# A decoder trunk on one core: PSUM reads, then weight splits, then the rest in every mixer step, and three output chunks by halves of k

## The diff under test

post is cut in two on both engines. first(j) keeps the reads of PSUM and what follows from them at once (gates, merges, residuals, attention), later(j) gets the rest (short convolutions, scans, pooling, scores, hidden state, norms). A step is now first, split, later. In MIX the first gc chunk moves up between the two wp chunks, and HIDDEN_T, which is defined as the place of that chunk, moves with it, from 29 to 28. project_two, which multiplied wo 0 and wo 1 by halves of k (all of the first halves, then the second ones), becomes project_three and takes in wo 2.

```diff
-MIX += [("gb", 0), ("gb", 1), ("pw", 0), ("gb", 2), ("gb", 3)] + [("wp", i) for i in range(2)]
-MIX += [("gc", i) for i in range(4)] + [("wm", i) for i in range(4)]
+MIX += [("gb", 0), ("gb", 1), ("pw", 0), ("gb", 2), ("gb", 3), ("wp", 0), ("gc", 0), ("wp", 1)]
+MIX += [("gc", i) for i in range(1, 4)] + [("wm", i) for i in range(4)]
...
 # ScalarE
-            def post(layer, j):
-
+            def first(layer, j):
                 kind, i = MIX[j]
                 if j in QK_NO:
                     qk_input(layer, QK_NO[j])
...
+                if kind == "wc":
+                    for q in (2 * i, 2 * i + 1):
+                        merged_hi(layer, q)
...
+            def later(layer, j):
+                kind, i = MIX[j]
                 if j == GATE_ROWS:
                     forget_rows(layer)
...
                 if j == HIDDEN_STD + 1:
                     act.wait_ge(hid_rst.sem, hid_rst.at(layer, 1))
                     for n in range(8):
                         ins = act.activation(q_t[:, n, :], q_t[:, n, :], ACT.Copy, scale=small[:, RST + n:RST + n + 1])
...
                 for c in range(SPL + layer, N_MIX + SPL):
-                    post(layer, c - SPL)
+                    first(layer, c - SPL)
                     if c < N_MIX:
                         split(layer, c, chunk_len(c))
+                    later(layer, c - SPL)
...
 # VectorE
+            def first(layer, j):
...
+                if kind == "wp":
+                    merge(layer, j, 2 * i, 2)
+                if kind == "wm":
+                    merge(layer, j, 4 + i, 1)
+                if kind == "wc":
+                    merge_conv(layer, j, i)
+                if WO0 <= j < XK0:
+                    residual(layer, j, j - WO0, h_mix)
...
+            def later(layer, j):
...
                 if j == HIDDEN_STD + 1:
                     dve.wait_ge(hid_std.sem, hid_std.at(layer, 1))
                     dve.reciprocal(small[:, RST:RST + 8], small[:, STD:STD + 8]).then_inc(hid_rst.sem, 1)
-                if kind == "wp":
-                    merge(layer, j, 2 * i, 2)
...
                 for c in range(SPL + layer, N_MIX + SPL):
-                    post(layer, c - SPL)
+                    first(layer, c - SPL)
                     if c < N_MIX:
                         split(layer, c, chunk_len(c))
+                    later(layer, c - SPL)
                     conv31(layer, c - SPL)
...
 # TensorE
-            def project_two(layer, c, xh, xl, ready):
+            def project_three(layer, c, xh, xl, ready):
 
                 for part in range(2):
-                    for j in (c, c + 1):
+                    for j in (c, c + 1, c + 2):
                         if part == 0:
                             pe.wait_ge(lo_done.sem, lo_done.at(layer, j + 1))
                             take_banks(layer, ("chunk", j))
...
                     if i == 0:
-                        project_two(layer, c, a_hi, a_lo, y_lo)
-                    elif i > 1:
+                        project_three(layer, c, a_hi, a_lo, y_lo)
+                    elif i > 2:
                         project(layer, c, a_hi, a_lo)
```

More of the change, by code:

```diff
@@ L817, in post @@
                     act.activation(flat(k_t[:, 2 * i:2 * i + 2, :]), bank(("chunk", j))[:, :], ACT.Copy).then_inc(xk_done.sem, 1)
+                if kind == "wc":
+                    for q in (2 * i, 2 * i + 1):
+                        merged_hi(layer, q)
+                if XQ0 + 1 <= j < XQ0 + 1 + HEADS:
+                    x_exp(layer, j - XQ0 - 1)
+                if XQ0 + 2 <= j < XQ0 + 2 + HEADS:
+                    x_copy(layer, j - XQ0 - 2)
+                for hd in X_OUT_AFTER.get(j, ()):
+                    x_out_hi(layer, hd)
+                if XO0 <= j < N_MIX:
+                    if layer and j == XO0:
+                        act.activation(warm, eps[:, 0:1], ACT.Sqrt)
+                    act.wait_ge(h_att.sem, h_att.at(layer, j - XO0 + 1))
+                    if layer == 0:
+                        for n in (2 * (j - XO0), 2 * (j - XO0) + 1):
+                            ins = act.activation(b_hi[:, n, :], h[:, n, :], ACT.Copy, scale=col(0, R_NORM + 16 + n))
+                        ins.then_inc(n_hi.sem, 1)
+                    square(layer, 2, j - XO0)
+                    if layer:
+                        for k in (2 * (j - XO0), 2 * (j - XO0) + 1):
+                            ins = act.activation(xf[:, k, :], h[:, k, :], ACT.Copy, scale=col(0, R_NORM + 16 + k))
+                        ins.then_inc(xg_done, 1)
+            def later(layer, j):
+                kind, i = MIX[j]
                 if j == GATE_ROWS:
@@ L861, in post @@
                     act.activation(b_hi[:, 4:8, :], c31[:, :, :], ACT.Copy).then_inc(ln_hi.sem, 1)
-                if kind == "wc":
-                    for q in (2 * i, 2 * i + 1):
-                        merged_hi(layer, q)
                 if j == WO0:
@@ L873, in post @@
                     norm_hi(layer, 1, a_hi)
[L874 to L892, removed]
             def ahead(layer, m):
@@ L947, in mixer @@
                     std(layer, 0)
-                    post(layer, 0)
+                    first(layer, 0)
+                    later(layer, 0)
                     norm_hi(layer, 0, a_hi)
                 for c in range(SPL + layer, N_MIX + SPL):
-                    post(layer, c - SPL)
+                    first(layer, c - SPL)
                     if c < N_MIX:
                         split(layer, c, chunk_len(c))
+                    later(layer, c - SPL)
                     if layer == 0 and c - SPL in MEM_STEPS:
@@ L1254, in _ @@
             tap_marks = [0] * CB
[L1256 to L1262, removed]
-                kind, i = MIX[j]
[L1264 to L1270, removed]
+            def first(layer, j):
+                kind, i = MIX[j]
                 if kind == "v":
@@ L1291, in post @@
                     ins.then_inc(u_done.sem, 1)
+                if j == PW:
+                    multiplied(layer, j)
+                    for g in range(NG):
+                        ins = dve.tensor_scalar(pooled[:, g, :], bank(("chunk", j), g // 2)[:, (g % 2) * HALF:(g % 2 + 1) * HALF], col(0, R_PS + g), None, ALU.mult)
+                    ins.then_inc(pw_done.sem, 1)
+                if kind == "wp":
[6 more added lines that the diff above has]
+                    residual(layer, j, j - WO0, h_mix)
+                if kind == "xv":
+                    x_value(layer, j, i)
+                if kind == "xq":
+                    multiplied(layer, j)
+                    dve.tensor_copy(flat(q_t[:, 2 * i:2 * i + 2, :]), bank(("chunk", j))[:, :]).then_inc(xq_done.sem, 1)
+                if XQ0 + 1 <= j < XQ0 + 1 + HEADS:
+                    x_probs(layer, j - XQ0 - 1)
+                for hd in X_OUT_AFTER.get(j, ()):
+                    x_out(layer, hd)
+                if XO0 <= j < N_MIX:
+                    residual(layer, j, j - XO0, h_att)
+                    if layer == 0 and j > XO0:
+                        gained_lo(j - XO0 - 1)
+            def later(layer, j):
+                kind, i = MIX[j]
+                if j == GATE_ROWS:
+                    dve.wait_ge(if_mul.sem, if_mul.at(layer, 1))
+                    dve.wait_ge(ifb_in.sem, ifb_in.at(layer, 32))
+                    ch.did(dve.tensor_scalar(rows[:, 0, :], ps[5][0:HEADS, 0:T], if_bias[0:HEADS, :], None, ALU.add))
+                    dve.tensor_scalar(rows[:, 1, :], ps[5][32:32 + HEADS, 0:T], if_bias[32:32 + HEADS, :], None, ALU.add).then_inc(if_dve.sem, 1)
+                if j in QK_NO:
+                    conv4(layer, QK_NO[j])
+                if j == GATE_ROWS + 1:
+                    gate_scans(layer)
+                if j == GATE_ROWS + 6:
+                    dve.wait_ge(if_tr.sem, if_tr.at(layer, 1))
+                    dve.tensor_copy(gcols[:, :], ps[6][:, 0:16]).then_inc(gcols_done.sem, 1)
                 if j == AT["pu", 1]:
@@ L1297, in post @@
                 if j == PW:
[L1298 to L1301, removed]
                     dve.wait_ge(pw_hi.sem, pw_hi.at(layer, 1))
@@ L1338, in post @@
                         lo(b_lo[:, 2 * i:2 * i + 2, :], k_t[:, 2 * i:2 * i + 2, :], b_hi[:, 2 * i:2 * i + 2, :]).then_inc(hid_lo.sem, 1)
[L1339 to L1344, removed]
                 if j == WO0:
@@ L1348, in post @@
                         dve.scalar_tensor_tensor(b_lo[:, k, :], mem_t[:, k, :], col(2, R_MEMG + k), as_f32(b_hi[:, k, :]), ALU.mult, ALU.subtract).then_inc(mem_lo.sem, 1)
+                if layer and j == XO0:
+                    ch.did(dve.tensor_scalar(sel_t, h[:, 0, :], 0.0, None, ALU.mult))
+                    ch.did(dve.tensor_scalar(y_hi_e, flat2(h)[:, 0:D], 0.0, None, ALU.mult))
+                    ch.link(dve.tensor_scalar(y_lo_e, flat2(h)[:, 0:D], 0.0, None, ALU.mult))
                 if j == XK0 + 1:
@@ L1351, in post @@
                     norm(layer, 1, R_NORM + 8, a_hi, a_lo)
```

## The program it belongs to

```python
def hybrid_mixer(xn, w_in, b_in, ...):
    proj = xn @ w_in + b_in
    c_a, c_b, p_u, m_q, m_k, m_v, m_z, m_i, m_f, g_pre = jnp.split(proj, offs, axis=-1)
    u = c_a * jax.nn.sigmoid(c_b)
    u = causal_depthwise_conv(u, conv_dw_w, conv_dw_b)          # 31 taps
    y_a = jax.nn.silu(layer_norm(u, conv_ln_g, conv_ln_b)) @ w_conv_out
    y_b = pool_mixer(p_u, pool_w, pool_scale) @ w_pool_out
    qk = jax.nn.silu(causal_depthwise_conv(jnp.concatenate([m_q, m_k], axis=-1), ...))
    h = mlstm_chunkwise(heads(q), heads(k) * (MLSTM_DH ** -0.5), heads(m_v), ig, lf)
    h = h * lax.rsqrt(jnp.mean(h * h, axis=-1, keepdims=True) + EPS)   # hidden normalisation
    h = h * mlstm_norm_g * jax.nn.sigmoid(m_z)
    y_c = h @ w_mlstm_out
    y = g[:, :, 0] * y_a + g[:, :, 1] * y_b + g[:, :, 2] * y_c
    return y @ w_out

for l in range(DEPTH):
    h = h + hybrid_mixer(rms_norm(h, norm_mix_g[l]), ...)
    h = h + memory_cross_attention(rms_norm(h, norm_xattn_g[l]), mem_n, ...)
    h = h + (swiglu if l % 2 == 0 else moe_swiglu)(rms_norm(h, norm_ffn_g[l]), ...)
```

## Where the time went without the edit

| | |
|---|---|
| median of 3 runs (lowest to highest) | 2060.58 us (2059.67 to 2061.08) |
| profiled execution: its own time, its span | 2059.43 us, 2057.7 us |
| TensorE (PE) busy in the span | 2025.9 us, 98% |
| VectorE (DVE) busy | 1631.0 us, 79% |
| ScalarE (ACT) busy | 1304.1 us, 63% |
| granted TensorE clock, mean | 0.996 of full speed |

### Its profile

How to read it: one execution, slowest core, us unless ns; L and a number is a source line. 1 busy time by engine, 2 the same in 40 slices (tenths; PEclk the granted TensorE clock), 3 DMA queues, 4 the chain that set the end, 5 groups by cost and what they waited for, 6 DMA issues and landing times.

```text
span 2057.7 us, 33552 instructions
## 1 busy us (share of the span) xinstructions
PE 2025.9 (98%) x12937; PEld 1843.8 (90%) x12937; DVE 1631.0 (79%) x1652; ACT 1304.1 (63%) x1168; POOL 9.3 (0%) x65
## 2 busy tenths in 40 slices
PE   8999999999999999999999999999999999999997
PEld 8999999999999999999988888888888888888886
DVE  6988866555558988866578898888889888898887
ACT  6666454444346566554467777777777777777776
POOL 0000000000000000000000000000000000000000
PEclk9999999999999999999999999999999999999999
DMA  8545545455554545555469999898999989999995
GB/s 251 174 129 165 185 161 187 138 161 189 184 184 142 183 132 164 170 190 164 161 242 375 335 368 372 321 381 325 367 363 345 375 325 370 342 365 375 321 379 188
DMA packets 309916, 527.23 MB, mean 256 GB/s; under 512 B 13598, under 2 KB 156598, under 8 KB 309814
## 3 DMA queue, kind: packets, MB, share of 16 engines
q1 hardware_dynamic: 309814, 525.81, 73.0%
HBM read 524.73 MB, written 1.05 MB: 256 GB/s over the span
## 4 chain that ended last, share of the span: by engine, by line
PE 80%; DVE 9%; ACT 5%; issue 4%; SPq 1%; DMA 0%; DVEq 0%; ACTq 0%
PE ps L1656 25%; PE ps L1658 24%; PE ps L1657 24%; DVE w_lo L1079 3%; ACT w_hi L685 2%; DVE c L1146 1%; PE ps L2027 1%; ACT w_hi L692 1%; PE ps L2102 1%; PE ps L1806 1%; PE ps L1826 1%; DVE a_lo L1079 1%; PE ps L1721 1%; DVE xf L1103 0%; PE ps L1770 0%
## 5 line engine op out<-in xcount | busy, mean ns | idle before, releaser
L1079 DVE TENSOR_TENSOR w_lo<-raw,w_hi 128x2048 fp32r<-128x2048 f32 (+1 forms) x330 | 752.5, 2282 | 246.9 <-ACT w_hi L685 181.9
L1656 PE MATMUL ps<-w_hi,a_hi 128*128 128x512 f32 (+1 forms) x1472 | 566.2, 385 | 2.2 <-DVE w_lo L1079 2.2
L1658 PE MATMUL ps<-w_hi,a_lo 128*128 128x512 f32 (+1 forms) x1472 | 560.5, 381 | 0.0
L1657 PE MATMUL ps<-w_lo,a_hi 128*128 128x512 f32 (+1 forms) x1472 | 559.6, 380 | 0.0
L1656 PE MATMUL ps<-a_hi,w_hi 128*128 128x256 f32 x1456 | 417.4, 287 | 4.0 <-DVE xf L1197 1.9
L1657 PE MATMUL ps<-a_lo,w_hi 128*128 128x256 f32 x1456 | 412.0, 283 | 0.0
L1658 PE MATMUL ps<-a_hi,w_lo 128*128 128x256 f32 x1456 | 411.8, 283 | 0.0
L692 ACT ACTIVATE w_hi<-raw 128x2048 fp32r<-128x2048 f32 x171 | 328.1, 1919 | 122.4 <-PE ps L1658 122.4
L685 ACT ACTIVATE w_hi<-raw 128x2048 fp32r<-128x2048 f32 (+1 forms) x159 | 299.9, 1891 | 59.0 <-PE ps L1658 42.7
L1658 PEld LDWEIGHTS ps<-w_hi,a_lo 128*128 128x128 f32 x1472 | 276.6, 188 | 53.6
L1656 PEld LDWEIGHTS ps<-w_hi,a_hi 128*128 128x128 f32 x1472 | 276.9, 188 | 53.0 <-DVE w_lo L1079 2.8
(11 more groups left out here) (314 smaller groups left out, 2144.6 us busy)
## 6 DMA issues: line engine op xcount, KB each, us to landing
raw<-in_moe_w SPq DMA_DIRECT2D x171, 1024.0 KB, 6.0
raw<-in_w_in SPq DMA_DIRECT2D x68, 1024.0 KB, 5.2
mem_t<-in_moe_w SPq DMA_DIRECT2D x56, 1024.0 KB, 5.7
area<-in_moe_w SPq DMA_DIRECT2D x56, 1024.0 KB, 5.7
xf<-in_moe_w SPq DMA_DIRECT2D x56, 1024.0 KB, 5.3
raw<-in_ffn_w SPq DMA_DIRECT2D x33, 1024.0 KB, 5.3
raw<-in_w_mlstm_out SPq DMA_DIRECT2D x8, 1024.0 KB, 5.0
raw<-in_w_out SPq DMA_DIRECT2D x8, 1024.0 KB, 5.0
```

The lines of the kernel that those rows point to most:

```text
L1079: return dve.tensor_tensor(dst, whole, as_f32(hi), ALU.subtract)
L1656: pe.matmul(dst, wh, xh, start=start, stop=False, skip_group_check=True)
L1657: pe.matmul(dst, wh, xl, start=False, stop=False, skip_group_check=True)
L1658: return pe.matmul(dst, wl, xh, start=False, stop=stop, skip_group_check=True)
```

## A guess before measuring

The prediction took TensorE to bound the kernel, busy for 98% of the span. Its terms, -9 + 9.6 + 8 + 1 = about +9.5 us, gave 2070 us, slower by 0.45%, with a range of 2062 to 2076 us.

## Measured

About level: a run takes 0.46% more time than it did.

| | before | after |
|---|---|---|
| median | 2060.58 us | 2070.19 us (5 runs, 2068.63 to 2071.24) |
| ratio, 95% interval | | 1.0046 (1.0034 to 1.0058) |
| profiled execution: its own time, its span | 2059.43, 2057.7 us | 2071.19, 2069.4 us |
| TensorE busy | 2025.9 us | 2031.2 us |
| granted TensorE clock, mean | 0.996 | 0.991 |

A forecast was written before the change was run, and what follows sets the result against it.

The forecast's parts named there:

- new order of the steps: TensorE in the mixers: nearly all waits for w_lo and wp 0's bank go, -9 us over both layers, restarts included.
- The wait at wo: Start of wo: TensorE stands 5.9 us for w_lo of wo 2 in place of 1.1, +4.8 us per layer, +9.6 in all.
- The squares after wo: Behind wo: the first squares, now behind the split and the copies of the memory, may cost +1 us.
- The transposes: Hidden transposes, one chunk earlier: wait some 4 us per layer for the hidden state's normalisation, +8 us.
- The other side: VectorE reaches the hidden reciprocal several microseconds sooner, transposes don't wait: -12 + 9.6, about 2058 us; chance of over 0.2% faster 0.09.

## Looking back

### Why the prediction was right

The main cause of the slowdown is project_three, which multiplies the first three chunks of the output projection (wo) by halves of k. It makes TensorE wait for w_lo, the low part, of the third chunk's weights, 5.74 us in layer 0 and 5.75 us in layer 1, and then run at half clock for another 3.5 to 4.3 us. With it put alone into the kernel before, the time was 2074.45 us against 2061.43; with it taken out of the changed kernel, 2057.1 us against 2070.19. Both ways it is worth 13 us. The changed kernel is the sum of three parts, each measured by a run that differs in that part alone:

| part | predicted | measured | by |
|---|---|---|---|
| new order of the steps (PSUM reads, split, rest) | -9 | -12.5 | order alone: 2048.23, before: 2060.70 |
| chunk gc 0 between the two wp chunks, transposes of the hidden state one chunk earlier | +8 | +8.9 | the same with the new chunk list: 2057.1 |
| halves of k over three chunks, squares behind them | +9.6 + 1 | +13.1 | the changed kernel: 2070.19 |
| sum | +9.6, given as about +9.5 | +9.5 | |

The runs were not all made on one chip. Set each against the kernel before that was timed beside it, and the three parts are -12.5, +8.1 and +13.9 us, so the last two are known to within 0.8 us only.

**The wait at wo, the step that decided the sign.** The prediction read from the trace of before that the third chunk's w_lo ended at 903.64 while TensorE was through with two half chunks at 897.8, and that the change moves neither against the other. It forecast a gap of 5.9 us in each layer; after the change the gap was 5.9 us from start to start (listed as a wait of 5.75). With the third chunk's split put ahead of the merge of the branches on both engines, the wait was 0.37 us and the kernel took 2054.75 us instead of 2070.19. So the cause is the place of that split behind the merges, which wait for each other across two engines, and not that three buffers stay in use. The term was still too small, 10.6 against 13.1 us, because it left out the clock. The granted clock fell to half while TensorE stood, and the products after the wait were 0.21 us apart instead of 0.12. About 20 such products cost 2.0 us in layer 0, and 16 cost 1.7 us in layer 1. With these 3.7 us and the 0.6 us of the squares below, the forecast 9.6 us come to 13.9; between the traces of before and after the places cost 13.7. The granted clock of 0.50 is the lower of its two levels, 1.2 and 2.4 GHz, and these rows show no third. The Trainium skill says the same in "TensorE: Matmul & The Clock Gate", part 1, "What's actually happening": idling puts the array on the lower level, and work brings it back. The same page, under "Back-to-back issue gap", gives the distance of products at the lower level as their columns divided by 1.2 GHz, which for 256 columns is an estimate of 0.213 us. The trace agrees with 0.21 us.

**The squares after wo.** The first sums of squares for the next norm now come behind a split and the copies of the memory, and they were priced at +1 us. Set against the kernel before, TensorE lost 0.3 us there in each layer in the trace, 0.6 in both: the right direction, and small.

**The transposes.** Each layer's normalised hidden state is transposed by TensorE, now one chunk earlier. The prediction had the transposes wait some 4 us per layer, from the end of gc 0 to the end of the normalisation. The first one waited 1.5 us and the next three about 0.25 us each, since each head is transposed as soon as it is normalised, while the next one still is. Between the traces with the old and the new chunk list, both in the new order and with halves over two chunks, the place costs 2.9 us in each layer, all of it at the full clock: 5.8 us where 8 were forecast. Another 2.4 us lie at the routing, the small products between the mixers and the experts, where the profiled execution with the new list had 13.7 us at the half clock and the other 6.8. That part was not traced to the chunk list: the changed kernel with the third split put ahead has the same early transposes, and it had 6.8 us of half clock at the routing. In the changed kernel's own trace a half clock behind the transposes of layer 0 adds 1.1 us, which the two traces here do not have. So the measured 8.9 us agrees with the forecast 8 partly by luck: the wait was too large in the forecast, and half clock that it did not have made up for it.

**What the new order gives.** The waits that the prediction added up, nine for w_lo and two for the bank of wp 0, came to 8.2 us, and it allowed 9. Alone the order gave 12.5 us (2048.23 against 2060.70), and in its trace TensorE gains 12.0 us on the kernel before over the two mixers. Two gaps of 0.5 us at the start of wp 1, listed as "issue", were not in that sum and went too. And the gaps, from start to start, are larger than the listed waits. This one in the kernel before, behind the attention norm, is listed as 1.18 us:

```profile
337.62 0.28 PE L1658 MATMUL ps<-b_hi,w_lo 128*128 128x256 f32 x1
339.09 0.39 PE L1656 MATMUL ps<-w_hi,b_hi 128*128 128x256 f32 x1 [1.18 <-DVE w_lo L1079]
339.31 0.28 PE L1657 MATMUL ps<-w_lo,b_hi 128*128 128x256 f32 x1
```

The starts are 1.47 and 0.22 us apart, in place of 0.12 and 0.12, so the gap was worth 1.45 us, and each of the 13 places was worth some 0.25 us more than its listed wait; a new gap of 0.5 us in each layer is taken off in the 12.0. Not one wait for w_lo was left in the list of the order alone.

**The other side.** The kernel was to come out faster if VectorE reached the reciprocal that the hidden normalisation waits for several microseconds sooner. It did not. The rows of layer 1, before and then after:

```profile
803.89 0.20 DVE L1310 RECIPROCAL small<-small 128x8 f32<-128x8 f32 x1
```

```profile
807.35 0.19 DVE L1338 RECIPROCAL small<-small 128x8 f32<-128x8 f32 x1
```

The trace after the change ran 3.2 us behind by then, so relative to TensorE the reciprocal came 0.3 us later.

The mechanisms were right, the sign with them; that the total was met to within 0.2 us is luck, because the errors offset: 3.5 us too little for the gain, 0.9 too little for the transposes, 2.5 too little for the halves.

### What to carry to other kernels

Before an engine is made to take in more work ahead of a wait, look in the trace for when the inputs of that added work are ready, and what stands before them in the order of the engine that makes them: here the split of the added chunk stood behind the very merges whose wait was to be hidden, and TensorE stood 5.75 us for it in layer 1. A change of several parts can hide a gain, so time the parts alone; the new order by itself was worth 12.5 us, and the other two parts used it up. Price a gap in TensorE from start to start, and add the products that follow at half clock where the profile shows them.

### What was not expected of the hardware

In the waits of 5.74 us and 5.75 us at wo the granted clock fell to 0.50 and stayed there for 6.8 us, 3.5 to 4.3 us of it with products running; in layer 1 these were 16 products in 3.5 us, where 35 in 4.0 us followed at the full clock. In layer 0 a much shorter gap, 1.5 us at the hidden transposes, the transposes themselves and their small waits were also followed by 3.4 us at half clock:

```profile
199.00:200.70 1.70, 1.41 (x9) 0.94 (x10) 0.55 (x2) 1.70 (x5) 0.00 (x0) 1.00 0.89 267
200.80:204.10 3.30, 3.30 (x17) 3.09 (x16) 0.00 (x0) 3.27 (x6) 0.00 (x0) 0.50 0.49 169
204.20:207.00 2.80, 2.80 (x26) 2.80 (x25) 1.67 (x1) 1.10 (x1) 0.00 (x0) 1.00 0.00 0
```

In layer 1 the same place, with the same first wait of 1.51 us, kept the full clock. So did the same place of layer 0 in the changed kernel with halves over two chunks again, with a first wait of 1.52 us:

```profile
198.90:200.70 1.80, 1.45 (x9) 0.98 (x10) 0.60 (x2) 1.80 (x6) 0.00 (x0) 1.00 0.86 282
200.70:204.20 3.50, 3.35 (x28) 3.12 (x28) 0.00 (x0) 3.47 (x6) 0.00 (x0) 1.00 0.45 154
```

So the same gaps cost the clock in one execution and not in another; what decides it stays open. Whether this also makes the 2 to 3 us by which the runs of one kernel spread was not tried, but the mean granted clock of the runs points that way: of that kernel's ten, two at 0.996 took 2054.39 and 2054.86 us, one at 0.995 took 2055.96 us, and seven at 0.994 took 2056.88 to 2057.33 us.
